# Half of a layer's modulation vectors made during the state-space stage instead of during the input projection

## The chip, the cores and the metric

The kernel runs on one core of one Trainium2 chip. The metric is the device time of one execution in microseconds (us). The trace gives each instruction its start in us from the start of the span, which runs from the first to the last instruction.

## The reference

One layer of a decoder whose two halves, attention and a state-space model, work beside each other. 512 prompt rows and 64 sample rows (8 sequences of 8) go through it, all in fp32.

```
mod = silu(c) @ w_ada + b_ada            # w_ada: 2048 x 12288, c: 9 rows (1 prompt, 8 samples)
shift1, scale1, gate1, shift2, scale2, gate2 = mod          # 2048 columns each
h    = LN(x) * (1 + scale1) + shift1
q, k, v, f, u = split(h @ w_in)
mix  = [attention(q, k, v, f) ; s5(u)] @ w_o                # s5: state inputs, a scan, outputs, a gate
x    = LN1(alpha * x + (1 + gate1) * mix)
h2   = LN(x) * (1 + scale2) + shift2
x    = LN2(alpha * x + (1 + gate2) * (relu(h2 @ w_up)^2 @ w_down))
```

shift1 and scale1 are wanted before the input projection, the two gates and shift2 and scale2 only after the output projection w_o.

## The kernel before, in words

The kernel is written engine by engine, with each engine's instructions in a fixed order and semaphores between them. No scheduler moves anything. The stages follow one another on every engine: the first modulation, the input projection (the loop over `PJ`, 8 chunks of 512 columns, each in 8 steps of two 128-row blocks of w_in), the prompt's attention (`p_pe`, `p_dve`, ...), the state-space part (`s_pe`, `s_dve`, `s_act`, `s_sp`, `s_pool`), the sample attention over the cache (`d_...`), the output projection and the feed-forward (`f_...`).

**The modulation.** w_ada is taken in 24 chunks of 512 columns, and a chunk in 8 *pieces* of 256 rows (one load of 512 KB, two fp32 matmuls that put 32 rows of c against 512 columns). The row blocks of a chunk go to four groups of 32 rows of one PSUM bank. When a chunk is complete, ACT copies the bank to SBUF, TensorE transposes it (the *turn*), and DVE adds the four groups and b_ada into `modT`; chunks of a gate are transposed back and stored to DRAM (the *gate* event). Chunks 0 to 7 (shift1, scale1) come before the projection. Chunks 8 to 23 are made in the projection: `ada_slot(e, x)` stands behind each of its 64 steps, does two pieces, and at fixed steps the turn and the gate of the chunk before. `ADA_END` does the last chunk's turn and gate behind the projection, and every engine's attention stage first waits in `ada_ready` until all 24 chunks and the stored gates are there. The loads use a ring of three buffers, `adr`.

**The state-space part.** TensorE transposes 16 blocks `Xn`, which DVE makes (`x_part`), and multiplies them with `U` (`inputs`). Between these, ACT copies the transposes to `XT` and the products to `Sj`. Then TensorE makes 8 blocks of a convolution kernel (`Kst`), which SP stores to DRAM (`kpad_d`) and loads back in shifted form into a ring of three buffers `Mb`. Meanwhile DVE runs the scan over `Sj`, and at its end `hs` and `Hd` are written, half of `Hd` by ACT. TensorE waits for both, transposes `hs`, and does the 8 blocks `outputs(b)`, each from one `Mb`, with `gates(q)` between them. At the start of the part `p_done` holds every engine until the attention is through. SP issues its transfers in one order, and each wait in that order holds all that stand behind it: first the small `h0r`, then, when GpSimd has cleared `zt`, the store of `zt`, then `Kst`, `Mb` and `wbd`.

Of the kernel before, what the change touches and what calls it, by code (L numbers as in the profile page):

```python
# [121 lines left out]
def program(nc, a, o):  # L122
    with ExitStack() as ctx:
# [3 lines left out]
        def at(name, shape, off, dt=F32):  # L127
            n = 4
            for s in shape[1:]:
# [17 lines left out]
                  "y_acc2": ("glu", 16), "qz0": ("gain", 1), "qz": ("powers", 1), "draw0": ("bb", 1),  # L147
                  "p_sum": ("scT", 1), "x1_in": ("wf_in", 16), "g2_in": ("gb_in", 48), "fin_q": ("sig", 16),
                  "fin_std": ("s_prm", 1), "fin_m": ("K_ev", 8), "fin_s": ("K_acc", 8), "fin_y": ("m_val", 20),
# [335 lines left out]

        def gate_index(m):

            return 4 * GATES.index(m // 4) + m % 4 if m // 4 in GATES else None

        def ada_events(x):  # L490

            n, ph = ADA1 + x // 4, x % 4
            if ph == 2 and n > ADA1:
                return "turn", n - 1
            if ph == 3 and n > ADA1 and gate_index(n - 1) is not None:
                return "gate", n - 1
            return None

        ADA_END = [("turn", ADA - 1), ("gate", ADA - 1)]
        NGP = 64  # L500

        def ada_ready(e):

            e.wait_ge(S("ada_g"), ADA)
            e.wait_ge(S("ada_m"), ADA)
            e.wait_ge(S("gate_row"), 8)
            e.wait_ge(S("gate_out0"), 64)
            e.wait_ge(S("gate_out1"), 64)

        def gate_dma(e, ev):  # L510
            kind, m = ev
            i = gate_index(m)
            if kind == "turn":
                return
            q = m % 4
# [12 lines left out]
        def ada_evac(e, own, ev):  # L528

            kind, m = ev  # L530
            i = gate_index(m)
            if kind == "turn":
                e.wait_ge(S("ada_t"), m + 1)
                m4 = modT[:, 4 * m:4 * m + 4, :]
                own(nc.vector.tensor_reduce(
                    m4, ps[7][:, :].rearrange("p (b j i) -> p b i j", b=4, j=4)[:, :, 0:9, :], AX.X, ALU.add))
                nc.vector.tensor_tensor(m4, m4, badaT[:, 4 * m:4 * m + 4].unsqueeze(2).to_broadcast([P, 4, 9]),
                                        ALU.add).then_inc(S("ada_m"), 1)
                return
            e.wait_ge(S("gate_acc"), i + 1)  # L540
            if i >= 2:
                e.wait_ge(S(f"gate_out{i % 2}"), 16 * (i // 2))
            nc.vector.tensor_copy(gstage[:, i % 2, :], ps[7][0:1 + NB, :]).then_inc(S("gate_row"), 1)

        def ada_event_pe(e, ev):
            kind, m = ev
            i = gate_index(m)
            if kind == "turn":
                e.wait_ge(S("ada_g"), m + 1)
                e.wait_ge(S("ada_m"), m)  # L550
                done = sum(1 for k in range(ADA1, m) if gate_index(k) is not None)
                if done:
                    e.wait_ge(S("gate_row"), done)
                for b in range(4):
                    mm = nc.tensor.transpose(ps[7][:, b * P:b * P + P], gpart[m % 2][:, b * P:b * P + P], ident[:, :])
                mm.then_inc(S("ada_t"), 1)
                return
            e.wait_ge(S("ada_m"), m + 1)
            for b in range(4):
                mm = nc.tensor.transpose(ps[7][0:1 + NB, b * P:b * P + P], modT[:, 4 * m + b, :], ident[:, :])  # L560
            mm.then_inc(S("gate_acc"), 1)

        def ada_slot(e, x):

            n, ph = ADA1 + x // 4, x % 4
            if ph == 0 and n >= ADA1 + 2:
                e.wait_ge(S("ada_g"), n - 1)
            if x == 4:
                e.wait_ge(S("lg"), 1)
            for q in (2 * ph, 2 * ph + 1):  # L570
                g = (n - ADA1) * NGC + q
# [312 lines left out]
        zs_d = scratch("zs_d", (AW, T, NJ))  # L884
        GH = GP // 2
        Y = [at(f"Y{i}", [P, GP, T + 1, GC], W0 + 18432 * i) for i in range(2)]
        Sj = at("Sj", [P, NJ, 2, GP], W0 + 36864)
# [40 lines left out]
        zr = at("zr", [P, 8, T, NJ], R0 + 16384)  # L928
        NX = GP // 2
        GLN = T * NJ // 2  # L930

        def p_done(e):
# [10 lines left out]
        def s_sp(e):  # L943
            p_done(e)
            for i, n in enumerate(["state_ssm_re", "state_ssm_im"]):
                for k in range(2):
                    e.dma_start(h0r[:, i, k, :], a[n][0, 4 * k:4 * k + 4].rearrange(
                        "b (gp r) n -> (b gp) (r n)", r=2)).then_inc(S("prm_in"), 16)
            e.wait_ge(S("zt"), 1)
            e.dma_start(kpad_d.rearrange("g c w -> (g c) w").rearrange("(p x) w -> p x w", p=P)[:, :, 0:112],  # L950
                        zt[:, :, :]).then_inc(S("k_out"), 16)
            e.wait_ge(S("K_ev"), 8)
            e.dma_start(kpad_d.rearrange("(gp r) c w -> (r c) gp w", r=2)[:, :, 112:240], Kst[:, :, :]).then_inc(
                S("k_out"), 16)
            e.wait_ge(S("k_out"), 32)

            def z_store(q):
# [54 lines left out]
        def s_pe(e):  # L1012
# [12 lines left out]
            def inputs(b):  # L1025
# [29 lines left out]
            for b in range(8):  # L1055
                if b >= 2:
                    e.wait_ge(S("K_ev"), b - 1)
                for q in range(4):
                    gp = 4 * b + q
                    acc = ps[4 + b % 2]  # L1060
                    nc.tensor.matmul(acc[0:32, q * P:q * P + P], Kbd[:, 0, gp, :], Y[0][:, gp, 0:T, :], start=True,
# [4 lines left out]
                                          start=False, stop=True)  # L1066
                mm.then_inc(S("K_acc"), 1)

            e.wait_ge(S("Hd"), 2)
# [189 lines left out]
        def s_dve(e):  # L1259
            own = owns["dve"]  # L1260
            p_done(e)
            V = nc.vector
            e.wait_ge(S("bb"), 1)
            e.wait_ge(S("powers"), 1)
# [97 lines left out]
        def s_act(e):  # L1362
            p_done(e)

            def state_inputs(b):
                if b == 0:
# [5 lines left out]
                                     ACT.Copy).then_inc(S("S_ev"), 1)  # L1372

            for b in range(NX):
                e.wait_ge(S("X_t"), b + 1)
# [4 lines left out]
                if b:  # L1380
                    state_inputs(b - 1)
            state_inputs(NX - 1)
            for b in range(8):
                e.wait_ge(S("K_acc"), b + 1)
                nc.scalar.activation(Kst[:, 4 * b:4 * b + 4, :], ps[4 + b % 2][0:32, :].rearrange(
                    "p (q w) -> p q w", q=4), ACT.Copy).then_inc(S("K_ev"), 1)
            e.wait_ge(S("hs"), 1)
            e.wait_ge(S("K_acc"), 8)
# [1041 lines left out]
        def _(e):  # L2430
# [21 lines left out]
            e.wait_ge(S("ada_used"), ADA1 * NGC)  # L2452
            for x in range(NGP):
                for g in (2 * x, 2 * x + 1):
                    if g >= 3:
                        e.wait_ge(S("ada_used"), ADA1 * NGC + g - 2)
                    n, q = ADA1 + g // NGC, g % NGC
                    e.dma_start(adr[g % 3][:, :, :],
                                wada[q * GK * P:(q + 1) * GK * P, n * CW:n * CW + CW].rearrange(
                                    "(k p) n -> p k n", p=P)).then_inc(S(f"adb_full{g % 3}"), 16)  # L2460
                if x + 3 < NGP:
# [3 lines left out]
            for x in range(NGP - 4, NGP):  # L2465
                if ada_events(x):
                    gate_dma(e, ada_events(x))
            for ev in ADA_END:
                gate_dma(e, ev)
            p_sp(e)  # L2470
# [100 lines left out]
        def _(e):  # L2571
# [27 lines left out]
            for g in range(NGT + LAG):  # L2599
                if g >= 6 and (g - 6) % 4 == 0:  # L2600
                    n = ADA1 + (g - 6) // 4
# [22 lines left out]
        def _(e):  # L2624
# [55 lines left out]
            for ev in ADA_END:  # L2680
                ada_event_pe(e, ev)
            p_pe(e)
# [6 lines left out]
        def _(e):  # L2689
# [48 lines left out]
            for g in range(NGT + LAG):  # L2738
                if g >= 3 and g - 3 < NGP and ada_events(g - 3):
                    ada_evac(e, own, ada_events(g - 3))  # L2740
# [11 lines left out]
                if 2 <= g < NGT:  # L2752
                    split_dve(e, g, g)
            for ev in ADA_END:
                ada_evac(e, own, ev)
            p_dve(e)
# [28 lines left out]
```

## Time and profile before

| | |
|---|---|
| median of 3 runs | 3304.62 us (3301.21 to 3306.66) |
| the profiled execution | 3303.59 us, its span 3301.8 us |
| TensorE (PE) busy | 2996.5 us, 91% of the span |
| weight load (PEld) busy | 2290.0 us, 69% |
| VectorE (DVE) busy | 1362.0 us, 41% |
| ScalarE (ACT) busy | 847.8 us, 26% |
| GpSimd (POOL) busy | 349.7 us, 11% |
| mean granted TensorE clock | 0.950 of full speed |

The shares are means over stages with different limits. The input projection lies between about 124 and 666 us of the span, the attention between 682 and 783, the state-space part between 783 and about 980. A row of the trace's order in time reads: start, duration, engine, line and operation, output and inputs, shapes, count, and in brackets how long the engine had sat idle and who ended that.

### The profile page before, as it was taken

The numbers are of one execution on the slowest core, as the hardware profiler recorded it, in microseconds if no ns is written. First come the engines' busy times: TensorE is split into PE (matmuls) and PEld (weight loads), VectorE is DVE, ScalarE is ACT, GpSimd is POOL, SyncE is SP. The second block draws the span as 40 slices with busy tenths as digits, with TensorE's granted clock in tenths as the row PEclk, the third lists the DMA queues.
The fourth block names the chain that finished last, engine by engine and source line by source line (L and its number), as shares of the span: only waits on it lengthen the run. The fifth ranks groups of instructions, "written<-read, shape, count | busy, mean of one in ns | idle before, by whom it ended". The sixth has DMA issues, their size and how long they took to land.

```text
span 3301.8 us, 40667 instructions
## 1 busy us (share of the span) xinstructions
PE 2996.5 (91%) x16401; PEld 2290.0 (69%) x16401; DVE 1362.0 (41%) x2221; ACT 847.8 (26%) x1240; POOL 349.7 (11%) x299
## 2 busy tenths in 40 slices
PE   5799999966578888899599999999999999999997
PEld 2466666644365555588488888888888888888876
DVE  2522211156814433434724433344343444334568
ACT  1311111144123322311622222122221222222224
POOL 1100000036012101100300000000000000001110
PEclk8999999987769999899699999999999999999999
DMA  8767667670168999734222222222222222223352
GB/s 304 231 192 198 201 194 222 195 101 9 38 155 308 366 356 366 282 111 126 85 83 81 80 83 83 83 83 81 86 77 89 83 83 77 86 81 104 101 157 92
DMA packets 240879, 479.79 MB, mean 145 GB/s; under 512 B 48131, under 2 KB 58611, under 8 KB 238955
## 3 DMA queue, kind: packets, MB, share of 16 engines
q1 hardware_dynamic: 230484, 439.60, 42.4%
q0 software_dynamic: 10208, 37.59, 3.7%
q8 instruction: 130, 2.13, 0.3%
q14 instruction: 57, 0.47, 0.0%
HBM read 455.71 MB, written 21.37 MB: 144 GB/s over the span
## 4 chain that ended last, share of the span: by engine, by line
PE 53%; DVE 3%; issue 1%; ACT 1%; DMA 0%; POOL 0%; DVEq 0%; ACTq 0%; SPq 0%
PE ps L303 8%; PE ps L305 8%; PE ps L304 8%; PE ps L298 7%; PE ps L299 7%; PE ps L300 7%; PE ps L307 4%; PE ps L308 4%; DMA raw<-in_w_down 0%; DVE yt L2233 0%; DVE yt L2413 0%; DVE yt L2228 0%; DVE yt L2350 0%; DVE yt L2351 0%; PE ps L2143 0%
## 5 line engine op out<-in xcount | busy, mean ns | idle before, releaser
L270 DVE TENSOR_TENSOR wlo<-raw,whi 128x1024 fp32r<-128x1024 f32 x344 | 429.1, 1250 | 939.8 <-ACT whi L265 939.8
L265 ACT ACTIVATE whi<-raw 128x1024 fp32r<-128x1024 f32 x344 | 362.9, 1056 | 1232.4 <-PE ps L308 1186.0
L298 PE MATMUL ps<-xhi,whi 128*128 128x512 f32 x1408 | 556.2, 395 | 15.1 <-DVE kT L2566 4.5
L300 PE MATMUL ps<-xhi,wlo 128*128 128x512 f32 x1408 | 550.6, 391 | 0.0
L299 PE MATMUL ps<-xlo,whi 128*128 128x512 f32 x1408 | 550.4, 391 | 0.0
L303 PE MATMUL ps<-whi,rhi 128*128 128x512 f32 x960 | 376.1, 392 | 5.0 <-DVE rsm L2337 3.9
L305 PE MATMUL ps<-wlo,rhi 128*128 128x512 f32 x960 | 374.5, 390 | 0.0
L304 PE MATMUL ps<-whi,rlo 128*128 128x512 f32 x960 | 374.2, 390 | 0.0
L298 PEld LDWEIGHTS ps<-xhi,whi 128*128 128x128 f32 x1408 | 265.9, 189 | 95.6 <-issue 37.4
L300 PEld LDWEIGHTS ps<-xhi,wlo 128*128 128x128 f32 x1408 | 265.8, 189 | 56.4
L299 PEld LDWEIGHTS ps<-xlo,whi 128*128 128x128 f32 x1408 | 266.0, 189 | 53.9
L2324 DVE TENSOR_TENSOR yt<-yt,ps 128x512 f32<-128x512 f32 x260 | 163.5, 675 | 206.2 <-ACT csm L2004 206.2
L1924 POOL TENSOR_TENSOR rlo<-rv,rhi 128x512 fp32r<-128x512 f32 x64 | 96.9, 1543 | 1343.5 <-ACT rhi L2017 1343.5
L303 PEld LDWEIGHTS ps<-whi,rhi 128*128 128x128 f32 x960 | 180.6, 188 | 43.9 <-issue 4.3
L305 PEld LDWEIGHTS ps<-wlo,rhi 128*128 128x128 f32 x960 | 180.6, 188 | 37.9
L304 PEld LDWEIGHTS ps<-whi,rlo 128*128 128x128 f32 x960 | 180.6, 188 | 37.2
L307 PE MATMUL ps<-whi,xsm 128*128 128x512 f32 x442 | 172.3, 390 | 0.0
L308 PE MATMUL ps<-wlo,xsm 128*128 128x512 f32 x442 | 172.2, 389 | 0.0
L303 PE MATMUL ps<-whi,xhi 128*128 128x512 f32 x360 | 143.7, 399 | 12.7 <-DVE wlo L270 7.1
L1546 PEld LDWEIGHTS ps<-ident,pg 128*128 128x128 f32 x1024 | 121.6, 149 | 45.5 <-issue 39.1
L1546 PE MATMUL ps<-ident,pg 128*128 128x128 f32 x1024 | 129.3, 289 | 23.3 <-DMA pg<-in_cache_k 17.9
L305 PE MATMUL ps<-wlo,xhi 128*128 128x512 f32 x360 | 141.6, 393 | 0.0
(515 smaller groups left out, 3556.3 us busy)
## 6 DMA issues: line engine op xcount, KB each, us to landing
adr<-in_w_ada SPq DMA_DIRECT2D x159, 512.0 KB, 5.8
pg<-in_cache_k SPq DMA_DIRECT2D x128, 512.0 KB, 8.3
pg<-in_cache_v SPq DMA_DIRECT2D x128, 512.0 KB, 5.7
raw<-in_w_up SPq DMA_DIRECT2D x128, 512.0 KB, 3.7
raw<-in_w_down SPq DMA_DIRECT2D x128, 512.0 KB, 3.8
raw<-in_w_in SPq DMA_DIRECT2D x64, 512.0 KB, 5.7
raw<-in_w_ada SPq DMA_DIRECT2D x33, 512.0 KB, 7.1
raw<-in_w_o SPq DMA_DIRECT2D x32, 512.0 KB, 4.8
```

The source lines that it names most:

```text
L265: nc.scalar.activation(whi[gl % NW][:, :, :], raw[gl % NR][:, :, :], ACT.Copy).then_inc(S("w_hi"), 1)
L270: nc.vector.tensor_tensor(wlo[gl % NW][:, :, :], raw[gl % NR][:, :, :], whi[gl % NW][:, :, :].bitcast(F32), ALU.subtract).then_inc(S("w_lo ...
L298: nc.tensor.matmul(acc[:, :], hw[:, k2, n], hi[:, k, :], start=st, stop=False)
L299: nc.tensor.matmul(acc[:, :], hw[:, k2, n], lo[:, k, :], start=False, stop=False)
L300: mm = nc.tensor.matmul(acc[:, :], lw[:, k2, n], hi[:, k, :], start=False, stop=en)
L303: nc.tensor.matmul(acc[:, :], hi[:, k, n], hw[:, k2, :], start=st, stop=False)
L304: nc.tensor.matmul(acc[:, :], lo[:, k, n], hw[:, k2, :], start=False, stop=False)
L305: mm = nc.tensor.matmul(acc[:, :], hi[:, k, n], lw[:, k2, :], start=False, stop=en)
L307: nc.tensor.matmul(acc[:, :], sm[:, k, :], hw[:, k2, :], start=st, stop=False)
L308: mm = nc.tensor.matmul(acc[:, :], sm[:, k, :], lw[:, k2, :], start=False, stop=en)
L1546: mm = nc.tensor.transpose(ps[KTB[h % 4]][:, k * P:k * P + P], pg[x % RING][:, h * DH:h * DH + DH], ident[:, :])
L2324: ins = V.tensor_tensor(y, y, src, ALU.add)
```

## The change

The 24 chunks get an order `ORD`: 0 to 11, then 20 to 23, then 12 to 19. The first 16 of them (shift1, scale1 and both gates) are made where chunks 0 to 15 were made before, so that the pieces fill the first 32 steps of the projection and its last 32 steps hold none. The other 8 chunks (shift2 and scale2, 64 pieces, 32 MB of w_ada) go into the state-space part, one piece at a time. 14 stand ahead of the first transpose of `Xn`, one behind each of the 16 `inputs(b)`, one behind each of the 8 blocks of `Kst`, and 26 behind these, ahead of the wait for `Hd` and `hs`. They have a ring of three buffers `adw`, which lies where `Mb` lies. The turn is now a matmul of the copied chunk with a 0/1 matrix `selj`, which adds the four groups too, and ACT adds b_ada. `ADA_END` is gone.

```diff
+        ORD = list(range(12)) + list(range(20, 24)) + list(range(12, 20))
+        NGP = 32
+        ADA2 = ADA1 + NGP // 4
...
         def ada_ready(e):
-            e.wait_ge(S("ada_g"), ADA)
-            e.wait_ge(S("ada_m"), ADA)
+            e.wait_ge(S("ada_g"), ADA2)
+            e.wait_ge(S("ada_m"), ADA2)
...
+        adw = [at(f"adw{i}", [P, GK, CW], R0 + 33280 + 4096 * i) for i in range(3)]
+        GW = 2 * NGP
+        PRE = 14
+        GX = GW + PRE
+        GK0 = GX + NX
+        GR = GK0 + 8
+        R_TURN = {GR + 4: ADA2 + 4, GR + 12: ADA2 + 5, GR + 20: ADA2 + 6, GR + 25: ADA2 + 7}
+        def adw_load(e, g):
+            if g >= GW + 3:
+                e.wait_ge(S("ada_used"), ADA1 * NGC + g - 2)
+            e.dma_start(adw[g % 3][:, :, :], ada_src(ORD[ADA1 + g // NGC], g % NGC)).then_inc(
+                S(f"adb_full{g % 3}"), 16)
+        def adw_pe(e, g):
...
+            e.wait_ge(S(f"adb_full{g % 3}"), ADB0[g % 3] + 16 * (g // 3) + 16)
+            for k2 in range(GK):
...
+                mm = nc.tensor.matmul(ps[4 + p % 2][32 * j:32 * j + 32, :], scT[:, k, :], adw[g % 3][:, k2, :],
+                                      start=k < 4, stop=k >= KC - 4)
+            mm.then_inc(S("ada_used"), 1)
+        def adw_part(e, p):
+            e.wait_ge(S("ada_used"), NGC * (p + 1))
+            nc.scalar.activation(gparw[p % 2][:, :], ps[4 + p % 2][:, :], ACT.Copy).then_inc(S("ada_g"), 1)
+        def adw_mod(e, p):
+            e.wait_ge(S("ada_t"), p + 1)
+            for b in range(4):
...
         def s_sp(e):
             p_done(e)
+            for g in range(GW, GW + 3):
+                adw_load(e, g)
...
             e.wait_ge(S("zt"), 1)
             e.dma_start(kpad_d.rearrange("g c w -> (g c) w").rearrange("(p x) w -> p x w", p=P)[:, :, 0:112],
                         zt[:, :, :]).then_inc(S("k_out"), 16)
+            for g in range(GW + 3, GR + 6):
+                adw_load(e, g)
             e.wait_ge(S("K_ev"), 8)
...
+            for g in range(GR + 6, 2 * GW):
+                adw_load(e, g)
             e.wait_ge(S("k_out"), 32)
+            e.wait_ge(S("ada_used"), NGC * ADA)
...
+            for g in range(GW, GX):
+                adw_pe(e, g)
             turn(0)
             for b in range(NX):
                 if b + 1 < NX:
                     turn(b + 1)
                 inputs(b)
+                adw_pe(e, GX + b)
+                if b in X_TURN:
+                    adw_turn(e, X_TURN[b])
...
+            for g in range(GR, 2 * GW):
+                adw_pe(e, g)
+                if g in R_TURN:
+                    adw_turn(e, R_TURN[g])
+            e.wait_ge(S("ada_g"), ADA)
+            e.wait_ge(S("ada_m"), ADA)
             e.wait_ge(S("Hd"), 2)
             e.wait_ge(S("hs"), 1)
...
             for b in range(8):
                 e.wait_ge(S("K_acc"), b + 1)
...
+            for p in range(ADA2 + 4, ADA):
+                adw_part(e, p)
+                adw_mod(e, p)
             e.wait_ge(S("hs"), 1)
```

The order on SP's queue at the start of the state-space part, first before, then with the change (`h0r` initial states, `kpad_d<-zt` the zero part of the stored kernel, `kpad_d<-Kst` its other part, `Mb` what comes back of it, `adw` the new ring):

```order
L633 DMA U<-u_d 16x64x72 x7
L947 DMA h0r<-in_state_ssm_re 128x128 [waits lf_out,usb_out,k_out1,ust_out,k_out0,v_out,tok_ev,p_o]
...
L947 DMA h0r<-in_state_ssm_im 128x128 x2
L950 DMA kpad_d<-zt 1024x1x112 [waits zt]
L953 DMA kpad_d<-Kst 32x32x128 [waits K_ev]
L978 DMA Mb_152<-kpad_d 16x8x128 [waits k_out]
```

```order
L958 DMA adw_174<-in_w_ada 128x2x512 [waits lf_out,usb_out,k_out1,ust_out,k_out0,v_out,tok_ev,p_o]
L958 DMA adw_175<-in_w_ada 128x2x512
L958 DMA adw_173<-in_w_ada 128x2x512
L1016 DMA h0r<-in_state_ssm_re 128x128 x2
...
L1019 DMA kpad_d<-zt 1024x1x112 [waits zt]
L958 DMA adw_174<-in_w_ada 128x2x512 [waits ada_used]
...
L1024 DMA kpad_d<-Kst 32x32x128 [waits K_ev]
...
L1052 DMA Mb_152<-kpad_d 16x8x128 [waits ada_used,k_out]
```

Three loads stand ahead of the wait for `zt`, 41 between it and the store of `Kst`, 20 between that and the first `Mb`; each of them waits for the piece three places ahead of it.

The order on TensorE where the scan's results are waited for, before (the last block of `Kst`, then the transposes of `hs`) and with the change (`gparw` is the copied chunk, `hs` as before):

```order
L1061 MATMUL ps<-Y_125,Kbd 32x128
L1063 MATMUL ps<-eye_167,dd 32x16
L1065 MATMUL ps<-Y_126,Kbd 32x128
L1074 MATMUL ps<-ident,hs 128x128 [waits S_ev,hs,Hd]
...
L1076 MATMUL ps<-ident,Hst 32x128
```

```order
L970 MATMUL ps<-adw_175,scT 32x512 [waits adb_full2]
L970 MATMUL ps<-adw_175,scT 32x512
L970 MATMUL ps<-adw_173,scT 32x512 [waits adb_full0]
...
L970 MATMUL ps<-adw_174,scT 32x512 [waits adb_full1]
...
L981 MATMUL ps<-selj,gparw_177 128x9 [waits ada_m,ada_g]
...
L1162 MATMUL ps<-ident,hs 128x128 [waits hs,Hd,S_ev,ada_m,ada_g]
...
L1164 MATMUL ps<-ident,Hst 32x128
```

26 pieces and four turns now stand between the last block of `Kst` and the transposes of `hs`, which wait for the last chunk's `modT` as well.

## Rows read from the trace of the kernel before

**Rows 1.** Windows: us, busy PE, PEld, DVE, ACT, POOL, PE clock, DMA share, GB/s

```profile
1800.00:1900.00 100.00, 100.00 (x444) 82.52 (x443) 41.02 (x51) 22.85 (x29) 6.07 (x4) 1.00 0.27 83
...
20.00:47.00 27.00, 20.45 (x96) 4.68 (x92) 1.95 (x4) 3.37 (x6) 0.62 (x1) 1.00 1.04 383
836.00:859.00 23.00, 22.83 (x192) 15.40 (x190) 21.45 (x75) 4.24 (x8) 0.11 (x1) 1.00 0.00 1
895.00:931.00 36.00, 35.59 (x200) 31.20 (x200) 5.87 (x13) 3.74 (x9) 0.61 (x1) 0.50 0.32 76
945.00:954.00 9.00, 9.00 (x95) 7.89 (x93) 0.52 (x1) 2.50 (x4) 0.00 (x0) 1.00 0.20 40
```

**Rows 2.** Order in time, PE, last slots of the projection (642 to 666 us)

```profile
642.08 1.06 PE L576 MATMUL ps<-adr,scT 128*32 128x512 f32 x8
...
649.65 1.07 PE L576 MATMUL ps<-adr,scT 128*32 128x512 f32 x8
...
657.22 1.06 PE L576 MATMUL ps<-adr,scT 128*32 128x512 f32 x8
658.22 0.66 PE L555 MATMUL ps<-ident,gpart 128*128 128x128 f32 x4
...
665.20 1.06 PE L576 MATMUL ps<-adr,scT 128*32 128x512 f32 x8
```

**Rows 3.** Order in time, all engines, end of the projection

```profile
666.36 0.60 ACT L2603 ACTIVATE gpart<-ps 128x512 f32<-128x512 f32 x1 [23.05 <-PE ps L576]
...
668.58 0.54 POOL L2530 DMA_DIRECT2D us_d<-csum  x1 [60.38 <-DVE csum L2745]
...
670.62 0.68 DVE L543 COPY gstage<-ps 9x512 f32<-9x512 f32 x1 [0.70 <-PE ps L560]
...
674.61 1.43 SPq L608 DMA_DIRECT2D tok<-qs_d  x1
```

**Rows 4.** Opening stage in order of time, and transfers of 640 to 680 us

```profile
24.43 3.06 SPq L2441 DMA_DIRECT2D raw<-in_w_ada  x3
...
32.52 3.08 SPq L2441 DMA_DIRECT2D raw<-in_w_ada  x3
...
31.43 1.05 PE L2652 MATMUL ps<-raw,scT 128*32 128x512 f32 x4 [0.30 <-DMA raw<-in_w_ada]
...
adr<-in_w_ada SPq DMA_DIRECT2D x5, 512.0 KB, 3.7
...
us_d<-csum POOLq DMA_DIRECT2D x1, 128.0 KB, 2.2
```

**Rows 5.** Order in time, start of the state-space part

```profile
790.48 5.09 POOL L694 TENSOR_TENSOR Y<-Y,ytmp 128x2304 f32<-128x2304 f32 x1
...
797.13 1.09 PE L1021 MATMUL ps<-ident,Xn 128*128 128x128 f32 x4 [15.04 <-DVE Xn L1161]
...
797.87 0.64 SPq L950 DMA_DIRECT2D kpad_d<-zt  x1
```

**Rows 6.** Order in time, PE: one state input at half clock, one at full clock

```profile
802.69 1.23 PE L1035 MATMUL ps<-U,XT 128*64 128x72 f32 x16
...
806.33 0.63 PE L1021 MATMUL ps<-ident,Xn 128*128 128x128 f32 x4 [0.72 <-DVE Xn L1160]
...
806.89 0.72 PE L1035 MATMUL ps<-U,XT 128*64 128x72 f32 x16
```

**Rows 7.** Order in time, from the last state input to the outputs

```profile
835.04 0.82 PE L1049 MATMUL ps<-ident,h0r 128*128 128x128 f32 x4
...
863.45 12.61 SPq L978 DMA_DIRECT2D Mb<-kpad_d  x24
876.10 7.53 SPq L985 DMA_DIRECT2D wbd<-in_w_glu  x16
...
891.02 0.43 DVE L1331 TENSOR_TENSOR hs<-hs,prm 128x256 f32<-128x256 f32 x1
...
891.48 3.71 ACT L1391 ACTIVATE Hd<-Hst 128x2048 f32<-128x2048 f32 x1 [32.02 <-DVE hs L1331]
...
895.24 0.69 PE L1074 MATMUL ps<-ident,hs 128*128 128x128 f32 x2 [36.41 <-ACT Hd L1391]
```

More of the change, by code:

```diff
@@ L492, in ada_events @@
             n, ph = ADA1 + x // 4, x % 4
-            if ph == 2 and n > ADA1:
+            if ADA1 < n <= ADA2 and ph == 2:
                 return "turn", n - 1
-            if ph == 3 and n > ADA1 and gate_index(n - 1) is not None:
+            if ADA1 < n <= ADA2 and ph == 3:
                 return "gate", n - 1
             return None
-        ADA_END = [("turn", ADA - 1), ("gate", ADA - 1)]
-        NGP = 64
         def ada_ready(e):
-            e.wait_ge(S("ada_g"), ADA)
-            e.wait_ge(S("ada_m"), ADA)
+            e.wait_ge(S("ada_g"), ADA2)
+            e.wait_ge(S("ada_m"), ADA2)
             e.wait_ge(S("gate_row"), 8)
@@ L569, in ada_slot @@
                 e.wait_ge(S("lg"), 1)
-            for q in (2 * ph, 2 * ph + 1):
+            for q in (2 * ph, 2 * ph + 1) if x < NGP else ():
                 g = (n - ADA1) * NGC + q
@@ L928, in program @@
         zr = at("zr", [P, 8, T, NJ], R0 + 16384)
-        NX = GP // 2
         GLN = T * NJ // 2
+        adw = [at(f"adw{i}", [P, GK, CW], R0 + 33280 + 4096 * i) for i in range(3)]
+        gparw = [at(f"gparw{i}", [P, CW], pos[0] + 2048 * i) for i in range(2)]
+        assert pos[0] + 4096 <= W0
+        selj = at("selj", [P, 32], FIN0)
+        GW = 2 * NGP
[3 more added lines that the diff above has]
+        GR = GK0 + 8
+        X_TURN = {2: ADA2, 5: ADA2 + 1, 12: ADA2 + 2}
@@ new lines, in adw_turn @@
+        def adw_turn(e, p):
+            e.wait_ge(S("ada_g"), p + 1)
+            e.wait_ge(S("ada_m"), p)
+            if p == ADA2:
+                e.wait_ge(S("selj"), B("selj") + 1)
+            for b in range(4):
+                mm = nc.tensor.matmul(ps[3][:, 16 * b:16 * b + 9], gparw[p % 2][:, b * P:b * P + P], selj[:, 0:9],
+                                      start=True, stop=True)
+            mm.then_inc(S("ada_t"), 1)
+        def adw_part(e, p):
+            e.wait_ge(S("ada_used"), NGC * (p + 1))
+            nc.scalar.activation(gparw[p % 2][:, :], ps[4 + p % 2][:, :], ACT.Copy).then_inc(S("ada_g"), 1)
@@ L932, in p_done @@
+        def adw_mod(e, p):
+            e.wait_ge(S("ada_t"), p + 1)
+            for b in range(4):
+                x = 4 * ORD[p] + b
+                ins = nc.scalar.activation(modT[:, x, :], ps[3][:, 16 * b:16 * b + 9], ACT.Identity,
+                                           bias=badaT[:, x:x + 1])
+            ins.then_inc(S("ada_m"), 1)
         def p_done(e):
@@ L2452, in _ @@
             e.wait_ge(S("ada_used"), ADA1 * NGC)
-            for x in range(NGP):
-                for g in (2 * x, 2 * x + 1):
+            for x in range(len(PJ) * NGC):
+                for g in (2 * x, 2 * x + 1) if x < NGP else ():
                     if g >= 3:
                         e.wait_ge(S("ada_used"), ADA1 * NGC + g - 2)
[L2457 to L2461, printed above, removed]
+                    n, q = ORD[ADA1 + g // NGC], g % NGC
+                    e.dma_start(adr[g % 3][:, :, :], ada_src(n, q)).then_inc(S(f"adb_full{g % 3}"), 16)
+                if x + 3 < len(PJ) * NGC:
                     load_p(x + 3)
```

57 lines of the change are left out of this document (37 added, 20 removed).

## The prediction, made before the changed kernel had run

> **What bounds the kernel now.** I read the windows first, to see which stage has which limit. In the projection, as in the feed-forward, TensorE is the limit: there it does 444 matmuls in 100 us at full clock, 0.2252 us each [rows 1]. Then the order in time of the two places that the change touches. In the projection the pieces stand between matmuls that have nothing to wait for, so each us of theirs is a us of the kernel [rows 2]. In the state-space part TensorE is not the limit. It sits idle for 15.0 us before the first transpose [rows 5], because DVE's first block and GpSimd's last products run beside each other until 795.6 us, and for 36.4 us before 895.24, because DVE's scan ends only at 891.45 and ACT's copy of `Hd` at 895.19 [rows 7]. The reader is to see two holes, 51 us together, and 64 pieces of some 1 us that might go into them. What decides is how fast these can come from DRAM, and what stands in line behind them.
>
> **What the projection gives back.** Two slots with nothing else in them start 7.57 us apart [rows 2]. The 28 matmuls of a step take 28 x 0.2252 = 6.31 us, so a slot costs 1.26 us. 31 slots lie ahead of the last matmul: 39.1 us. A turn makes its period 665.20 - 657.22 = 7.98, 0.41 more, and seven turns go: 2.9 us. The eight gates stay. Behind the last matmul the path was: copy of the last chunk, turn, sum, gate copy at 670.62, its store, and only then the loads `tok` at 674.61 [rows 3]. With the gates long stored, `tok` waits for the store of `csum`, issued at 668.58 and 2.2 us on its way [rows 3, 4], that is until 670.8, and this store comes some 0.6 us earlier still, since ACT no longer copies a chunk (0.60 us) ahead of it. I take 4.4 us, with 0 (another load is late instead) and 5.4 as bounds. Together 46.4 us, between 42 and 47.5. All of attention moves forward by it and is otherwise as it was.
>
> **What a piece costs in its new place.** In the projection two pieces share 1.06 us, since they use four groups of columns beside each other. Alone, a piece takes 1.05 us at full clock, 0.04 us later the buffer is loaded again, and a lone load lands after 3.7 us [rows 4]. A ring of three so gives one piece per (3.7 + 1.05 + 0.04) / 3 = 1.60 us. The opening stage shows the floor: six loads in 32.52 - 24.43 = 8.09 us, 1.35 us each, with six buffers and the transfer engines full (383 GB/s) [rows 1, 4]. At half clock a piece takes at most 2.1 us, and the ring gives one per 1.95. I take 1.7, near the lower end, as pieces that waited for loads ran at a granted clock of 1.00 between 20 and 47 us [rows 1].
>
> The Trainium skill speaks against that. TensorE: Matmul & The Clock Gate, section "HAM oscillation — how this bites in real kernels", says that matmuls that come in short bursts between waits for transfers let the clock fall back to half and start each burst cold. By it the ring would give one piece per 1.95 us and the sum below would be 3319 us. The trace has the opposite in the opening stage, though there with one piece per 1.35 us.
>
> **Ahead of the first transpose: +24.4 us.** Three pieces are loaded at once when the part starts. The fourth load stands behind the wait for `zt`, and GpSimd clears that only after its last product (790.48 + 5.09 = 795.57). SP issues the store of `zt` at 797.87 for 0.64 us [rows 5]. So load 4 leaves at 798.5, just when the first transpose ran before. It lands 3.7 us later, and up to 1.2 us more behind the 448 KB of the store: 803.4. Its piece is done at 804.5, ten more at 1.7 us each make 821.5, against 797.13. The 15 us hole thus takes three pieces, and eleven push the part back. DVE and ACT stand still meanwhile, as only two blocks `Xn` have buffers.
>
> **Beside the state inputs: +5 us.** Before, DVE set the pace, and 16 blocks took from 797.13 to 835.04, 37.9 us [rows 5, 7]. At full clock a transpose keeps TensorE for 806.89 - 806.33 = 0.56 us and the products 0.72 [rows 6]. With a piece of 1.05 and some 0.15 us of handing over that is 2.5 us, 40 us for 16, and 1.8 for three turns (0.6 each, near the 0.66 of the turn before [rows 2]). The products take 1.23 us at half clock [rows 6], and I give the first two blocks 2 us for that: 43 us in place of 37.9. DVE's pace is no longer the limit, TensorE's is.
>
> **Beside the 8 blocks of `Kst`: +9.8 us.** They took 23 us with TensorE full at clock 1.00 [rows 1]. Eight pieces of 1.05 + 0.1 and a turn of 0.6 come on top. The last block then ends at 859.0 + 24.4 + 5.1 + 9.8 = 898.3.
>
> **Behind them: the ring is the end.** Two of the 26 pieces have landed, the third ends 4.8 us later, and 23 more at 1.7 us make 39.1: 942.2. The last chunk then goes through ACT's copy (0.6), the turn (0.65) and four small additions (bounded by 0.6 and 1.5, I take 1.0): 944.5 or so. Only behind these stands ACT's half of `Hd`, 3.71 us [rows 7], and TensorE starts on `hs` at 948.3. The scan moves by 24.4 + 5.1 only, to 891.45 + 29.5 = 921, and is no longer what is waited for. It covers 26 pieces in part, not whole. The loads of `Mb` wait for the last piece too, for they use its buffers. Eight issues at 12.61 / 24 = 0.53 us and a landing of 2 to 4 us, as the loads have [rows 4], end between 948.5 and 950.5, beside the transposes of `hs`, so they cost little more. The end of the stretch moves from 895.24 to 948.3, +53.1 us.
>
> **The sum.** 3303.59 (the profiled execution, 1.03 below the median) - 46.4 + 53.1 = 3310.3. Against the median it is 3311, and I give that: slower, by 6.4 us or 0.2%. 0.2%, 6.6 us, is about what a measurement of this kernel can tell from no change, so "slower" and "the same" are near each other.
>
> **Rivals.** *Half clock.* If the burst rule holds in the state-space part, the 33 ring steps cost 0.25 us more each, +8. If the state inputs, too, run half their time at half clock, where a block takes some 4.4 us (1.09 for the transpose [rows 5], 1.23 and 2.1), that is +14 more: 3319 to 3333. For it: these stages changed their clock before as well, and pieces keep TensorE busy for only 1.05 of 1.7 us. Against: TensorE has more to do there than before, when it mostly held full clock. Chance 0.22.
>
> *Outputs at full clock.* Before, TensorE comes out of 36 us of rest and does the first four blocks of outputs at 0.50, about 8.6 us each, although busy for 35.59 of 36 us; later two take 9 us at 1.00 [rows 1]. If the pieces keep the clock up until the outputs begin, four blocks could save 4 x 4 = 16 us. But `wbd` (7.53 us of issues) and 24 loads `Mb` (12.61 us), which the scan hid, now come after the last piece [rows 7], and the fourth `Mb` lands only near 968 us, which leaves 7 to 11: 3300 to 3304, no slower than before. It is decided by whether the clock survives the 4 us of rest between the last turn and `hs`. I think not. Chance 0.18.
>
> *The ring runs at the floor.* If three buffers fed TensorE at 1.35 us per piece, 33 steps would save 11.5 us: 3299.5, faster, as the wait for the ring would nearly be gone. The point is a load that lands in 3.0 us instead of 3.7, and no lone load did. Chance 0.10.
>
> The forecast itself (3303 to 3317 by its own terms) gets 0.50. The range runs from 3297 (the floor, or outputs at full clock with the larger tail) to 3329 (half clock in most of the part). Out of the cases: faster by over 0.2% 0.15, within 0.2% 0.36, slower 0.49.
>
> **What would show it.** Projection: the slots' period falls to 6.3 us in its second half, and attention starts some 46 us earlier. State-space part, counted from the end of attention: the first transpose 39 us in (14.4 before), the fourth piece only after `zt`; state inputs 43 us; after `Kst` a row of pieces with gaps ended by `adw` loads, 1.6 to 2.0 us apart, and ACT's `Hd` copy behind the last addition, long after `hs`. I am wrong if `zt` comes before the attention ends, if pieces run closer than 1.5 us, or if the transposes of `hs` still follow the scan at once.

## The result, and the profile after

The changed kernel takes 3316.18 us (median of 7 runs, 3312.31 to 3324.82), the kernel before 3304.62 in the same session (3301.21 to 3309.96). The ratio is 1.0038, with a 95% interval of 1.0027 to 1.0049: slower by 9 to 16 us. The prediction said slower, 3311 us, in a range of 3297 to 3329.

The page of the changed kernel, its first lines and the row of part 6 on the moved loads:

```profile
span 3312.9 us, 40748 instructions
...
PE 3031.4 (92%) x16433; PEld 2299.6 (69%) x16433; DVE 1359.0 (41%) x2206; ACT 853.2 (26%) x1272; POOL 348.8 (11%) x299
...
adw<-in_w_ada SPq DMA_DIRECT2D x64, 512.0 KB, 4.5
```

The span is 11.1 us longer, and a moved load lands 4.5 us behind its issue, not 3.7 as a lone load did in [rows 4]. The order in time at the end of the projection (answers to [rows 3]):

```profile
623.26 0.51 SPq L616 DMA_DIRECT2D tok<-qs_d  x1
...
631.56 2.82 PE L713 MATMUL ps<-ident,tok 64*128 64x64 f32 x24 [12.31 <-DMA tok<-us_d]
```

`tok` is issued 51.35 us earlier than in [rows 3]. The first transposes of `tok` started at 681.56 us before, so attention starts 50.0 us earlier. 4.6 of these stand ahead of the projection (the opening stage ended at 124.1 us in this execution and at 128.7 in the one of before, though nothing differs there), and 45.4 are the projection's.

Attention ends at 736.0 us. The start of the state-space part, in order of time on SP, GpSimd and TensorE (answers to [rows 5]):

```profile
736.03 1.42 SPq L958 DMA_DIRECT2D adw<-in_w_ada  x3
...
743.84 5.10 POOL L702 TENSOR_TENSOR Y<-Y,ytmp 128x2304 f32<-128x2304 f32 x1
...
751.23 0.64 SPq L1019 DMA_DIRECT2D kpad_d<-zt  x1
751.92 99.78 SPq L958 DMA_DIRECT2D adw<-in_w_ada  x41
...
756.95 4.49 PE L970 MATMUL ps<-adw,scT 128*32 128x512 f32 x12 [11.80 <-DMA adw<-in_w_ada]
762.58 1.05 PE L970 MATMUL ps<-adw,scT 128*32 128x512 f32 x4 [1.14 <-DMA adw<-in_w_ada]
...
776.23 1.05 PE L970 MATMUL ps<-adw,scT 128*32 128x512 f32 x4 [1.39 <-DMA adw<-in_w_ada]
777.22 1.09 PE L1095 MATMUL ps<-ident,Xn 128*128 128x128 f32 x8
```

Three loads leave at once; the fourth leaves at 751.92, behind the store of `zt`, which GpSimd could clear only after its last product. The last eight pieces start (776.23 - 762.58) / 7 = 1.95 us apart, each 1.05 us long, at a granted clock of 1.00 (762 to 777 us), with TensorE idle in between for the next load. The first transpose comes 41.2 us behind the end of attention (14.4 before). Then TensorE sets the pace of the state inputs, and behind `Kst` the ring again. TensorE, DVE and ACT from one block of the state inputs to the transposes of `hs` (answers to [rows 6, 7]):

```profile
790.10 0.66 PE L1095 MATMUL ps<-ident,Xn 128*128 128x128 f32 x4
790.68 0.72 PE L1109 MATMUL ps<-U,XT 128*64 128x72 f32 x16
791.34 1.05 PE L970 MATMUL ps<-adw,scT 128*32 128x512 f32 x4
...
850.06 3.12 PE L970 MATMUL ps<-adw,scT 128*32 128x512 f32 x8 [2.97 <-DMA adw<-in_w_ada]
854.94 1.92 PE L970 MATMUL ps<-adw,scT 128*32 128x512 f32 x4 [1.76 <-DMA adw<-in_w_ada]
...
858.60 4.96 PE L970 MATMUL ps<-adw,scT 128*32 128x512 f32 x12
...
868.53 1.05 PE L970 MATMUL ps<-adw,scT 128*32 128x512 f32 x4 [0.22 <-DMA adw<-in_w_ada]
...
873.84 0.65 DVE L1427 COPY Hd<-h 128x512 f32<-128x512 f32 x1
...
897.66 1.05 PE L970 MATMUL ps<-adw,scT 128*32 128x512 f32 x4 [1.22 <-DMA adw<-in_w_ada]
899.40 1.06 PE L981 MATMUL ps<-selj,gparw 128*128 128x9 f32 x8 [0.70 <-ACT gparw L988]
...
900.50 0.74 ACT L995 ACTIVATE modT<-ps,badaT 128x9 f32<-128x9 f32 x4 [1.15 <-PE ps L981]
901.12 3.66 ACT L1493 ACTIVATE Hd<-Hst 128x2048 f32<-128x2048 f32 x1
...
905.02 0.66 PE L1162 MATMUL ps<-ident,hs 128*128 128x128 f32 x2 [4.56 <-issue]
```

From 868.53 to 897.66 16 pieces start, 1.94 us apart. TensorE's last wait, 4.56 us, ends with ACT's copy of `Hd` (901.12 + 3.66). The scan's last copy on DVE ends at 874.49, so for 30 us the kernel waits for pieces and for what stands behind them. The windows of the changed kernel (answers to [rows 1]):

```profile
777.00:815.00 38.00, 37.68 (x408) 20.87 (x408) 33.21 (x87) 22.70 (x46) 0.00 (x0) 1.00 0.74 220
845.00:867.00 22.00, 16.03 (x52) 3.55 (x46) 20.45 (x78) 1.93 (x6) 3.07 (x3) 0.63 0.82 266
868.00:899.00 31.00, 18.99 (x82) 4.30 (x80) 6.22 (x11) 2.92 (x11) 0.00 (x0) 1.00 0.79 252
905.00:941.00 36.00, 35.56 (x200) 31.19 (x200) 5.88 (x13) 3.60 (x9) 0.61 (x1) 0.50 0.46 104
```

The state inputs keep TensorE full at clock 1.00. The pieces behind `Kst` have 0.63 at first and 1.00 later. The first four blocks of outputs run at 0.50 as they did before.

The same landmarks, read from every trace below, in us: attention from the first transposes of `tok` to ACT's last copy; from there to the first transpose of `Xn`; state inputs (to `h0r`); `Kst` (to its last product); on to the end of the last piece; on to `hs`; and the sum of the last five.

| kernel | attention | first transpose | state inputs | Kst | last piece | hs | sum |
|---|---|---|---|---|---|---|---|
| before | 101.2 | 14.4 | 37.9 | 23.8 | - | 36.4 | 112.5 |
| changed | 104.4 | 41.2 | 38.5 | 29.5 | 53.5 | 6.3 | 169.0 |
| zt late (1st, 2nd) | 102.1, 105.0 | 31.1, 31.6 | 38.5, 38.7 | 29.5, 29.5 | 54.6, 57.1 | 6.5, 7.1 | 160.2, 163.9 |
| Hd first | 104.5 | 41.0 | 38.5 | 29.5 | 56.4 | 3.4 | 168.8 |
| six buffers | 104.9 | 31.3 | 38.5 | 29.5 | 41.3 | 6.3 | 146.8 |
| loads once | 104.4 | 14.5 | 40.0 | 29.5 | 15.4 | 15.5 | 114.8 |
| 3 pieces ahead | 110.2 | 8.9 | 44.1 | 27.9 | 75.9 | 6.3 | 163.1 |
| three edits | 104.8 | 23.8 | 38.5 | 29.5 | 42.4 | 2.6 | 136.8 |
| six chunks, Hd first | 104.9 | 15.9 | 38.4 | 30.7 | 19.8 | 12.8 | 117.6 |
| seven chunks, Hd first | 105.0 | 14.0 | 39.3 | 41.3 | 23.3 | 2.6 | 120.5 |
| six chunks | 110.2 | 16.3 | 39.1 | 30.7 | 20.4 | 9.1 | 115.6 |
| six chunks, three buffers | 104.5 | 16.9 | 37.7 | 35.2 | 23.4 | 7.1 | 120.2 |
| four chunks, three buffers | 104.4 | 14.5 | 41.3 | 27.9 | 13.0 | 19.3 | 115.9 |

### The profile page after: what moved, and what is told of

The parts are those of the page before. It is cut to its first block, busy times and chain, and to the rows that moved or that the text cites. A ratio compares the mean times of both kernels' runs of the same rounds, so it can differ in the third digit from the quotient of the medians.

```text
span 3312.9 us, 40748 instructions
## 1 busy us (share of the span) xinstructions
PE 3031.4 (92%) x16433; PEld 2299.6 (69%) x16433; DVE 1359.0 (41%) x2206; ACT 853.2 (26%) x1272; POOL 348.8 (11%) x299
## 3 DMA queue, kind: packets, MB, share of 16 engines
q1 hardware_dynamic: 230484, 439.60, 42.4%
## 4 chain that ended last, share of the span: by engine, by line
PE 54%; DVE 3%; issue 1%; ACT 1%; DMA 0%; POOL 0%; DVEq 0%; ACTq 0%; SPq 0%
PE ps L303 8%; PE ps L304 8%; PE ps L305 8%; PE ps L298 7%; PE ps L299 7%; PE ps L300 7%; PE ps L307 4%; PE ps L308 4%; DVE yt L2335 0%; DVE yt L2515 0%; DVE yt L2330 0%; DVE yt L2453 0%; DVE yt L2452 0%; PE ps L2245 0%; DVE stats L2339 0%
## 5 line engine op out<-in xcount | busy, mean ns | idle before, releaser
L304 PE MATMUL ps<-whi,xlo 128*128 128x512 f32 x360 | 141.1, 392 | 0.0
```

The lines of the kernel that those rows point to most:

```text
L304: nc.tensor.matmul(acc[:, :], lo[:, k, n], hw[:, k2, :], start=False, stop=False)
```

## The experiments

The theory is that of the prediction: 64 loads through three buffers, of which the fourth waits for GpSimd, pace the part, and the scan covers them only in part. The rivals are TensorE's own work and clock, the place of the pieces, and the transfer engines. Every edit is to the changed kernel, and three dots in an edit stand for lines left out.

**The store of `zt` later** (run twice).

```diff
-            e.wait_ge(S("zt"), 1)
-            e.dma_start(kpad_d.rearrange("g c w -> (g c) w").rearrange("(p x) w -> p x w", p=P)[:, :, 0:112],
-                        zt[:, :, :]).then_inc(S("k_out"), 16)
             for g in range(GW + 3, GR + 6):
                 adw_load(e, g)
+            e.wait_ge(S("zt"), 1)
+            e.dma_start(kpad_d.rearrange("g c w -> (g c) w").rearrange("(p x) w -> p x w", p=P)[:, :, 0:112],
+                        zt[:, :, :]).then_inc(S("k_out"), 16)
```

> The store of zt, and SP's wait for it, stand behind the loads up to the store of Kst instead of ahead of the fourth load; nothing else is changed. Theory of the prediction (the part is fed by a ring of three loads, and the fourth waits for GpSimd): load 4 leaves some 5 us after the first three instead of at 751.9 us, 11 pieces at 1.9 us follow, the first transpose comes at about 767 us instead of 777.2, and everything behind it moves by the same 10 us: about 3306 us, no slower than the kernel before by more than 0.1%. Rival (the hole is filled by TensorE work or by contention with the loads of the state-space part, not by the wait): the first transpose moves by under 3 us and the time stays at 3313 to 3316.

3311.26 us, ratio 1.0031 (1.0016 to 1.0046). SP and TensorE in order of time in this kernel:

```profile
731.68 1.42 SPq L958 DMA_DIRECT2D adw<-in_w_ada  x3
...
737.77 33.05 SPq L958 DMA_DIRECT2D adw<-in_w_ada  x17
...
762.80 1.09 PE L1095 MATMUL ps<-ident,Xn 128*128 128x128 f32 x8
```

The fourth load leaves 6.1 us behind the first three (15.9 in the changed kernel), and the first transpose comes 10.1 us earlier, as expected. The times showed less than that, so the kernel ran again.

> The kernel with the store of zt behind the loads once more, with more rounds, because its trace showed 8.9 us less between the end of attention and the transposes of hs, but its times only some 3 us less than the changed kernel's, with an interval of 10 us. If the trace is right, the time is 1.001 of the kernel before (3306 us); if the gain is given back elsewhere in most executions, it stays at 1.003 (3312 us) and the trace shows where.

3308.72 us, 1.0014 (1.0004 to 1.0024), 8 us below the ratio of the changed kernel. In this second trace the first transpose is 9.6 us earlier, but the pieces behind `Kst` take 57.1 us in place of 53.5. So the wait is worth some 10 us where it stands, of which 8.8 and 5.1 reach `hs` in the two traces. By the times the gain is 2 and 8 us. The first interval overlaps that of the changed kernel (1.0027 to 1.0049), the second lies wholly below it, so a gain is shown, and its size is not. The forecast of 3306 us, with the whole of the 10 us coming through, was too much.

**`Hd` ahead of the last chunk.**

```diff
-            for p in range(ADA2 + 4, ADA):
+            for p in range(ADA2 + 4, ADA - 1):
                 adw_part(e, p)
                 adw_mod(e, p)
...
                                  ACT.Copy).then_inc(S("Hd"), 1)
+            adw_part(e, ADA - 1)
+            adw_mod(e, ADA - 1)
```

> ACT makes its half of Hd ahead of the copy and the four additions of the last chunk instead of behind them; nothing else is changed. Theory of the prediction: the 3.7 us of the Hd copy leave the end of the stretch, but TensorE then meets the loads Mb, whose first eight land at about 904.5 us, so that the outputs start some 2 us earlier: 3314 us. Rival A (only the copy is in the way): 3.7 us or more, 3312. Rival B (the copy is not in the path): no change.

3318.53 us, 1.0035 (1.0021 to 1.005): no gain that can be seen, though one of 2 us (0.0006) would be too small for this interval. All engines in order of time at the end of the stretch:

```profile
895.58 3.71 ACT L1493 ACTIVATE Hd<-Hst 128x2048 f32<-128x2048 f32 x1
...
904.84 12.51 SPq L1052 DMA_DIRECT2D Mb<-kpad_d  x24
...
908.20 0.66 PE L1162 MATMUL ps<-ident,hs 128*128 128x128 f32 x2 [0.88 <-issue]
...
911.48 1.13 PE L1176 MATMUL ps<-U,Mb 128*128 128x72 f32 x4 [1.76 <-DMA Mb<-kpad_d]
```

The copy is out of the way (`hs` 3.4 us behind the last piece instead of 6.3), but TensorE now waits for `Mb`, whose loads start when the last piece has left their buffers. The two waits lie beside each other, and taking one away frees 0.9 us: 6.7 us from the last piece to the outputs, 7.6 in the changed kernel (6.3 and 1.3). The pieces themselves took 56.4 us behind `Kst` in this trace and not 53.5, so it can't show the small gain in the whole.

**Six buffers.** Three more in the space of `Kst` until its first block, three more in the space of `Kbd` and `XT` behind its last. The order of the pieces, and of the turns but for a slot here and there, stays. The store of `zt` now stands ahead of the seventh load, and GpSimd waits for the last piece before it fills the tile `one`.

```diff
...
+        xbuf = [at(f"adx{i}", [P, GK, CW], W0 + 92160 + 4096 * i) for i in range(3)]
+        xbuf += [at(f"ady{i}", [P, GK, CW], W0 + (75776, 79872, 87552)[i]) for i in range(3)]
...
+            allowed = [0, 1, 2]
+            if RING == 6 and g < GK0:
+                allowed += [3, 4, 5]
+            if RING == 6 and g >= GR:
+                allowed += [6, 7, 8]
...
-            for g in range(GW, GW + 3):
+            for g in range(GW, GW + 6):
                 adw_load(e, g)
```

> Six buffers for the pieces of the state-space part instead of three (three more in the space of Kst up to its first block, three in the space of Kbd and XT behind its last); order of the pieces as it was, the store of zt still ahead of the next loads, now the seventh. Theory of the prediction (latency of a load over the number of buffers sets the pace): six pieces are done before zt is cleared, eight more come at about 1.4 us behind 756 us, so the first transpose is at 768 instead of 777.2 us, and the 26 pieces behind Kst take about 38 us instead of 54: together 22 to 25 us, 3291 to 3294 us, faster than the kernel before. Rival (transfers are the limit, shared with the stores and the gather of this part, or TensorE at half clock is): the pieces stay 1.8 us or more apart behind Kst, and the time falls by 10 us at most, 3306 or more.

3293.84 us, 0.997 (0.9958 to 0.9981): faster than the kernel before, and as forecast. TensorE in order of time behind `Kst`, and then the window of that stretch:

```profile
863.49 1.05 PE L1018 MATMUL ps<-ady,scT 128*32 128x512 f32 x4 [0.29 <-DMA ady<-in_w_ada]
864.94 1.05 PE L1018 MATMUL ps<-adw,scT 128*32 128x512 f32 x4 [0.39 <-DMA adw<-in_w_ada]
866.22 1.05 PE L1018 MATMUL ps<-adw,scT 128*32 128x512 f32 x4 [0.23 <-DMA adw<-in_w_ada]
867.57 1.05 PE L1018 MATMUL ps<-adw,scT 128*32 128x512 f32 x4 [0.30 <-DMA adw<-in_w_ada]
```

```profile
850.00:876.00 26.00, 21.76 (x93) 4.81 (x93) 12.96 (x16) 3.28 (x11) 0.20 (x1) 0.95 0.91 334
```

The pieces start (867.57 - 863.49) / 3 = 1.36 us apart, the 1.35 of the opening stage in [rows 4]. With three buffers the latency of the loads sets the pace (252 GB/s and a DMA share of 0.79 from 868 to 899 us). With six the pace is that of the opening stage, where the transfer engines were full (334 GB/s and 0.91 here, 383 GB/s and 1.04 there).

**Loads once.**

```diff
...
         def adw_load(e, g):
 
             if g >= GW + 3:
-                e.wait_ge(S("ada_used"), ADA1 * NGC + g - 2)
+                return
...
-            e.wait_ge(S(f"adb_full{g % 3}"), ADB0[g % 3] + 16 * (g // 3) + 16)
+            if g < GW + 3:
+                e.wait_ge(S(f"adb_full{g % 3}"), ADB0[g % 3] + 16 * (g // 3) + 16)
```

> Leaves out all loads of pieces in the state-space part but the first three, so that its 64 pieces multiply by old weights; TensorE, ACT and the order are as they were. Theory of the prediction (loads, not TensorE's work, hold the part): the first transpose comes at 755 us, the state inputs take 38 us and Kst 29 as in the changed kernel, the 26 pieces behind it with their turns 31, and the transposes of hs start near 858 instead of 905: about 3270 us. Rival (the 64 pieces cost their place on TensorE, at half clock where it rests): the time falls by under 15 us, to 3301 or more.

3262.94 us, 0.9868 (0.9849 to 0.9887). TensorE in order of time:

```profile
737.21 8.86 PE L971 MATMUL ps<-adw,scT 128*32 128x512 f32 x56 [4.60 <-DMA adw<-in_w_ada]
747.75 0.63 PE L1096 MATMUL ps<-ident,Xn 128*128 128x128 f32 x4 [1.67 <-DVE Xn L1250]
...
829.85 2.77 PE L971 MATMUL ps<-adw,scT 128*32 128x512 f32 x20
833.31 1.06 PE L982 MATMUL ps<-selj,gparw 128*128 128x9 f32 x8 [0.70 <-ACT gparw L989]
848.09 0.66 PE L1163 MATMUL ps<-ident,hs 128*128 128x128 f32 x2 [13.72 <-ACT Hd L1494]
```

All 64 pieces, their turns and copies are still there, and `hs` comes 114.8 us behind the end of attention, 2.3 more than before. So of the 56.5 us that the stretch grew by, 54.2 hang on the loads. That includes what it costs that the loads keep the pieces apart, so that each has the price of a lone one. I had expected the first transpose 4.5 us later and 31 us for the pieces behind `Kst`, not 15.4: back to back, a piece takes 0.45 us (32 matmuls, eight pieces, in 3.64 us). It uses two of the four groups of columns and the next piece the other two, so I take it that their matmuls run beside each other. 1.05 us is the price of a lone one.

**Three pieces ahead of the first transpose**, so 37 behind `Kst`. The turns, copies and additions follow the pieces by the same distances.

```diff
...
-        PRE = 14
+        PRE = 3
...
```

> Three pieces instead of 14 stand ahead of the first transpose; 16 beside the state inputs and 8 beside Kst as before, so 37 instead of 26 behind Kst; three buffers, the store of zt ahead of the fourth load as in the changed kernel. Theory of the ring (all 64 loads go through three buffers one behind the other, so the end of the pieces hangs on their number, not on their place): the first transpose is back near 15 us behind the end of attention (41.2 in the changed kernel), but 11 more pieces at 1.9 us behind Kst give the 21 to 26 us back, hs starts 165 to 170 us behind the end of attention (169.0) and the time stays at 3312 to 3318. Rival (the push of the first transpose is a cost of its own, as the sum of the prediction adds it up, since the scan comes later by it): hs comes some 20 us earlier, 3292 to 3297.

3318.51 us, 1.0051 (1.0034 to 1.0068), no faster than with 14. Attention ended 5.8 us later in this execution, but GpSimd's products did not, so here I count from the first transposes of `tok`: the fourth load leaves 120.2 us in (120.4 in the changed kernel), the state inputs end 163.2 us in (184.2), the last piece ends 267.0 us in (267.1), and `hs` starts 273.3 us in (273.5). The scan is done 21 us earlier and waits for the same last piece. The ring decides, not the place.

**Three edits together** (`zt` late, `Hd` first, six buffers).

> The changed kernel with its eight chunks in the same places, with three edits together: six buffers, the store of zt behind the loads up to the store of Kst, ACT's half of Hd ahead of the last chunk. Theory of the ring: with zt out of the way 14 pieces at 1.4 us end some 22 us behind the end of attention (31.3 with six buffers alone), the rest as with six buffers, hs near 137 instead of 146.8, about 3284 us. Rival (the loads of pieces are then held by the state-space part's own loads and the transfer engines): hs at 143 or later, 3290 or more.

3286.34 us, 0.9951 (0.9935 to 0.9967), `hs` at 136.8 as expected. The first transpose comes 7.5 us earlier than with six buffers alone, and `hs` follows the last piece by 2.6 us instead of 6.3; but the outputs then start 3.8 us behind `hs` instead of 1.3, as they wait for `Mb`. Behind `Kst` 26 pieces and four turns still take 42.4 us.

**Fewer chunks moved.** Six chunks, 16 pieces beside `Kst` and 9 behind; seven, with 24 beside `Kst`. Both with the three edits; the edit shown is that for six.

```diff
...
-        NGP = 32
+        NGP = 40
...
-        PRE = 14
+        PRE = 7
+        XP = [1, 1, 1, 1, 1, 1, 1, 1, 1, 1, 1, 1, 1, 1, 1, 1]
+        KP = [2, 2, 2, 2, 2, 2, 2, 2]
...
```

> As the kernel with three edits, and only six chunks (48 pieces) in the state-space part, the first two chunks of the shift stay in the projection: 7 pieces ahead of the first transpose, 16 beside the state inputs, two beside each block of Kst, 9 behind. Theory (the scan covers as many pieces as can be loaded and multiplied beside it; what the ring can't bring by then is paid): last piece some 108 us behind the end of attention, hs at 115 to 117 (112.5 before), the projection gives back 35 of the 45 us: 3302.5 - 35 + 3 (attention as in the changed kernel) + 3 = 3273 to 3276 us. Rival (something else of the change costs, or the clock falls): 3285 or more.

> As the kernel with six chunks, but seven (56 pieces) in the state-space part, three beside each block of Kst, 9 behind. Theory: the 8 further pieces lengthen the blocks of Kst by 8.5 us, last piece some 116 us behind the end of attention, hs at 119 to 122; one more chunk out of the projection is worth 5.2 us, so about as with six chunks: 3273 to 3277 us. Rival (the pieces still lie in the cover of the scan): hs at 116, 3270.

Six: 3277.22 us, 0.9915 (0.9895 to 0.9935). Seven: 3282.4 us, 0.9927 (0.9902 to 0.9951); the two can't be told apart, and both lie above their forecasts (3273 to 3276 and 3273 to 3277). The eight further pieces of the seventh chunk lengthen `Kst` by 10.5 us. In the kernel with six chunks the early `Hd` has turned into a wait. ACT and TensorE in order of time:

```profile
862.70 3.71 ACT L1549 ACTIVATE Hd<-Hst 128x2048 f32<-128x2048 f32 x1 [16.98 <-DVE hs L1477]
866.32 0.58 ACT L1038 ACTIVATE gparw<-ps 128x512 f32<-128x512 f32 x1
...
866.95 1.88 PE L1031 MATMUL ps<-selj,gparw 128*128 128x9 f32 x8 [10.04 <-ACT gparw L1038]
...
869.71 0.66 PE L1217 MATMUL ps<-ident,hs 128*128 128x128 f32 x2 [0.88 <-issue]
```

The last piece was done at 856.92, but its copy stands behind `Hd`, which waits for the scan.

> The kernel with six chunks and six buffers, but with ACT's half of Hd behind the last chunk again, as in the changed kernel. In the run with six chunks TensorE waited 10.0 us for the copy of the last chunk, since its pieces were done 5.8 us before the scan and the copy stood behind Hd. Theory: from the first transpose of tok to that of hs it takes 219 us (222.5 in the run with six chunks, 213.7 in the kernel before), about 3272 to 3275 us. Rival (the wait is not in the path): 222, 3276 to 3278.

3275.5 us, 0.9915 (0.9902 to 0.9929), 0.5 us above the forecast. From the end of attention `hs` comes 2.0 us earlier, at 115.6, and TensorE there waits for ACT's `Hd` copy right behind the scan, as in the kernel before. From `tok` it is 225.8 us, not 219, since attention took 110.2 us in this execution. In the time the two can't be told apart.

> The same six chunks in the same places through three buffers instead of six, the store of zt behind the loads, Hd as in the changed kernel. Theory of the ring: three buffers bring one piece per 1.9 us, which holds the seven pieces ahead of the first transpose up by 2 to 3 us and the nine behind Kst by 4 to 5, of which the scan covers a part: 222 to 226 us from tok to hs, 3277 to 3282. Rival A (the number of chunks alone decides, the ring is covered): 219. Rival B (three buffers keep the whole price per piece): 235 or more, 3290.

3279.85 us, 0.9916 (0.9898 to 0.9933), 224.7 us from `tok` to `hs`, inside the 222 to 226 of the theory. From the end of attention it is 120.2 us, 4.6 more than the same order with six buffers (115.6). In the time there is no difference to six buffers.

**Four chunks, three buffers**, `NGP = 48`, `PRE = 3`, one piece beside each block of `Kst` and 5 behind.

> Four chunks (32 pieces: 3 ahead of the first transpose, 16 beside the state inputs, 8 beside Kst, 5 behind) through three buffers, the other four in the projection; the store of zt behind the loads, Hd as in the changed kernel. Theory (the loads fit under the scan with three buffers): the last piece is done 10 us or more ahead of the scan, 217 to 220 us from tok to hs (213.7 before), and the projection gives back 25 to 28 us: 3281 to 3285. Rival (each piece costs its place on TensorE or a transfer wherever it stands): hs later in proportion, by half of the 60 us of the changed kernel, 3300 or more.

3284.26 us, 0.994 (0.9925 to 0.9954). The last piece is done 19.3 us ahead of `hs`, under the scan; `hs` comes 220.3 us behind `tok`. Where the loads fit under the cover, the moved pieces cost 3.4 us of the stretch (115.9 against 112.5). From the opening stage to `tok` this trace takes 21.9 us less than the kernel before, where 25 to 28 were expected, and all but the 3.4 us and 3.2 more of attention is kept.

## Why the prediction was right

The side and the mechanism were right: the projection gives back a sum that the wait for the loads in the state-space part exceeds. What was mis-sized is the pace of the ring, 1.7 us per piece in the prediction and 1.94 to 1.95 in the trace. Step by step, in us of the two profiled executions:

| step | predicted | measured |
|---|---|---|
| projection, to the start of attention | -46.4 | -45.4 |
| attention | 0 | +3.3 |
| ahead of the first transpose | +24.4 | +26.8 |
| beside the state inputs | +5.1 | +0.6 |
| beside `Kst` | +9.8 | +5.7 |
| pieces behind `Kst`, less the scan's cover | +13.8 | +23.4 |
| opening stage, and everything behind `hs` | 0 | -4.6 and +1.3 |
| sum | +6.7 | +11.1 |

That the sum came so near is in part luck. Its steps are off by up to 9.6 us, some up and some down. The 4.6 us of the opening stage, in which the kernels don't differ, fell on the right side too: without them the two executions lie 15.7 us apart.

- *The projection* was sized well, its tail too. In other traces of the same code it gave back up to 50.0, more than the bound of 47.5.
- *Attention "as it was"* was wrong by 3.3 us. Without the gate's transposes TensorE rests 12.3 us there (11.0 before), and in the first 9 us of attention its granted clock is 0.50 (0.61 in the same 9 us before). Whether all 3.3 come from that stays open: in other traces of the same code attention took 102.1 to 110.2 us.
- *Ahead of the first transpose*: the fourth load behind `zt` was right, and 10 us of the 26.8 are that wait. The other term was mis-sized: the pieces come 1.95 us apart, not 1.7, as a load takes 4.5 us with three on their way and not 3.7. (4.5 + 1.05 + 0.04) / 3 = 1.86 is what the prediction's own formula gives with it.
- *State inputs and `Kst`*: I charged each piece 1.05 us of TensorE. A block of the state inputs takes 2.22 us from one group of transposes to the next, its piece included, not 2.5, since the next matmuls start beside it; that is 0.15 us below the 2.37 of DVE's pace before. The two blocks at half clock did not occur. The prediction's own terms also add up to 43.8 us (40, 1.8 and 2), not to the 43 that it goes on with.
- *Behind `Kst`*: the largest error, again the pace of the ring. 53.5 us for 26 pieces in place of 43.9: the last 16 are 1.94 us apart, and the first ten took 23.3 us at a granted clock of 0.63, beside the gather of `lfr` and the store of `Kst`. TensorE waited 2.97 and 1.76 us for loads there, and at half clock the pieces took longer as well (4.96 us for three). Of the 9.6 us above the forecast some 4 lie in the last 16 pieces, the rest in the first ten, and how much of that is due to the loads and how much to the clock stays open.
- *The tail* was 6.3 us, as predicted (6.1).

Of the rivals, half clock did not set the pace where the pieces were 1.94 us apart: the clock was 1.00. It did come in part, in the first ten pieces here and, in other traces with three buffers, further on: 0.82 from 864 to 898 us in the second trace with `zt` late, and 0.69 from 871 to 904 us with `Hd` first. There the pieces behind `Kst` took 57.1 and 56.4 us in place of 53.5. No run changes the clock alone, so its share is not shown.

The Trainium skill, TensorE: Matmul & The Clock Gate, section "HAM oscillation — how this bites in real kernels", has bursts of matmuls with waits of some 3 to 5 us for transfers between them, and each burst starts at half clock. The prediction took that to hold for shorter waits too. The trace fits the page where TensorE had waited 2.97 us: the clock was 1.00 from 847 to 850 us and 0.50 from 853 to 856. From 868 to 899 us no wait for a load was over 1.5 us, and the clock stayed at 1.00 with TensorE busy for 18.99 us of 31.

The pace of the half-clock rival, 1.95, was nevertheless the measured one, for another reason: the landing of the loads. Outputs at full clock did not come (0.50). The floor of 1.35 is real, but it takes six buffers.

## What to carry to other kernels

Work moved under another engine's wait cost here what its loads cost, not what its matmuls cost. To size such a move, count loads times (landing time over buffers) against the cover, with the landing time at the depth that will be in flight, and look what the first loads stand behind in their queue. Move only as much as fits: here four chunks of eight with three buffers, or six, brought 0.6 to 0.85%, where all eight lost 0.4%. Where two waits end side by side, as `Hd` and `Mb` did, taking one away shows little (0.9 us here).

## What the runs showed that I had not expected

- A load of 512 KB lands after 4.5 us (median) with three buffers, and after 5.7 with six (the 37 into the first three of them), yet the six bring a piece per 1.36 us.
- Pieces back to back take 0.45 us each at clock 1.00, and 1.05 us alone.
- TensorE held clock 1.00 from 868 to 899 us while busy for 61% of the time, and 0.50 in the outputs from 905 to 941 while busy for 99%.
- The same attention code took 102 to 110 us from one execution to another, and in the longest one TensorE ran its second half at a granted clock of 0.78 (0.94 in a shorter one). Differences below some 5 us between two traces are to be read by stage, not from the span.
